# The closing gate and norm stage: products of p moved ahead, weight rounding on GpSimd, output scaling on VectorE

### What does this kernel compute?

```python
mix = jnp.concatenate([pool_out, conv_out], axis=-1) @ w_out[i]
h = layer_norm(DN_ALPHA * x + mix, ln1_g[i], ln1_b[i])              # (1, 1024, 1024) float32
moe = hierarchical_moe(h, ...)                                      # 32 experts, two for each token
y = layer_norm(DN_ALPHA * h + moe, ln2_g[i], ln2_b[i])
ple = (p[i] @ w_ple_proj[i]) * jax.nn.sigmoid(y @ w_ple_gate[i])    # p: (1024, 256)
x = layer_norm(DN_ALPHA * y + ple, ln3_g[i], ln3_b[i])
```

### Which lines change?

The products of p with the projection are made for all tiles ahead of the first gate product, and ScalarE copies each into the space that x held (`xh`). p is loaded in one transfer. GpSimd rounds all ten weight rows, each as its transfer has landed; before it rounded four and ScalarE six, after all had landed. The rows of h have a place of their own, part of it over the projection's weights. The gate products alternate between two pairs of banks, and the transposes of the next tile stand between the two halves of a tile's products. The output is scaled and shifted by VectorE in two operations, for every tile as before for the last alone. The last tile is finished and stored in halves. The 24 groups of warming matmuls ahead of the stage are gone.

```diff
-        h01 = [at(f"h01{t}", [P, D], f32, RING + SLOT + GU + 8192 + t * 4096) for t in range(2)]
+        hq = [at(f"hq{j}", [P, D], f32, RING + SLOT + GU + 8192 + j * 4096) for j in range(2)]
+        hq_rest = at("hq_rest", [P, 4, D], f32, RING + GU)
+        pa = at("pa", [P, TT, DP], f32, RING + 2 * SLOT + 24576)
...
+            sp.wait_ge(down_done, loaded(1))
+            sp.wait_ge(part_in[SLOTS - 1][4], REST - 16)
+            sp.dma_start(wpr[:, :, :], w_ple_proj[0].rearrange("(k q) n -> q k n", q=P)).then_inc(part_in[0][4], 16)
+            sp.wait_ge(part_in[SLOTS - 1][5], REST - 16)
+            load_gate(0)
+            sp.wait_ge(gu_done, loaded(3))
+            sp.wait_ge(part_in[0][4], REST)
+            sp.dma_start(pa[:, :, :], p[0].rearrange("a (t q) n -> q (a t) n", q=P)).then_inc(p_in, 16)
+            sp.wait_ge(part_in[0][0], REST)
+            load_gate(1)
+            sp.wait_ge(p_in, 16)
+            load_gate(2)
+            sp.wait_ge(part_in[0][1], REST)
+            load_gate(3)
...
+            sp.wait_ge(ple_done, TT)
+            sp.wait_ge(yp_in[0], 32)
+            sp.wait_ge(yp_in[1], 32)
+            sp.dma_start(h_tile(2), h_tiles[:, 2, :]).then_inc(h_again[0], 16)
+            sp.dma_start(hq_rest[:, 1:4, :], h_tiles[:, 3:6, :]).then_inc(h_again[1], 16)
...
-            for k in range(POOL_HIGHS):
+            for k in range(KP + KC):
+                pool.wait_ge(ple_landed(k), REST)
...
-            def scale_shift(t, b, _):
-                pool.wait_ge(n3_ready, t + 1)
-                nc.gpsimd.tensor_tensor(ob[b][:, :], ob[b][:, :], g3[:, :], MUL).then_inc(m3_ready, 1)
-                pool.wait_ge(m3_ready, t + 1)
-                nc.gpsimd.tensor_tensor(ob[b][:, :], ob[b][:, :], b3[:, :], ADD).then_inc(o_ready, 1)
...
+            def keep_product(t):
+                act.wait_ge(ple_done, t + 1)
+                nc.scalar.activation(xh[:, t, :].rearrange("q (c n) -> q c n", c=2), ple_banks(t), CP).then_inc(pr_ready, 1)
...
+            scale_h(0)
+            scale_h(1)
+            for t in range(3):
+                keep_product(t)
+                high_p(t + 2)
...
+            high_y(0)
+            keep_y(0)
+            keep_product(6)
+            deviation2(1)
+            keep_product(7)
+            scale_h(2)
+            for t in range(TT):
+                if t:
+                    deviation3(t - 1)
+                gate_half(t, 0)
+                if t + 1 < TT:
+                    high_y(t + 1)
+                    keep_y(t + 1)
+                if t + 2 < TT:
                     deviation2(t + 2)
-                if at_least >= 1:
-                    gate_half(t - 1, 1, first=(at_least == 1))
-                    deviation3(t - 1)
-
-            for t in range(2):
-                scale_h(t)
-            for t in range(2):
-                deviation2(t)
-            pairs(act, last_tile)
-            for c in range(2):
-                gate_half(TT - 1, c)
+                if t + 3 < TT:
+                    scale_h(t + 3)
+                gate_half(t, 1)
...
-                V.tensor_tensor(z3[:, :], sg3[:, :], bank(5, 2), MUL).then_inc(ln3_own, 1)
+                V.tensor_tensor(z3[:, :], sg3[:, :], xh[:, t, :], MUL).then_inc(ln3_own, 1)
...
+                V.scalar_tensor_tensor(ob[b][:, :], z3[:, :], mv3[:, 0:1], g3[:, :], SUB, MUL).then_inc(ln3_own, 1)
                 dve.wait_ge(sd3_ready, t + 1)
-                dve.wait_ge(var3_ready, t + 1)
-                V.reciprocal(sd3[:, 0:1], sd3[:, 0:1]).then_inc(ln3_own, 1)
-                if at_least >= 2:
-
-                    dve.wait_ge(o_stored[b], (t - b) * 8)
-                if at_least == TT - 1:
-                    dve.wait_ge(ln3_in, 32)
-                    V.scalar_tensor_tensor(ob[b][:, :], z3[:, :], mv3[:, 0:1], g3[:, :], SUB, MUL).then_inc(n3_ready, 1)
-                    dve.wait_ge(ln3_own, n + 4)
-                    dve.wait_ge(n3_ready, TT)
-                    dve.wait_ge(o_ready, TT - 1)
-                    V.scalar_tensor_tensor(ob[b][:, :], ob[b][:, :], sd3[:, 0:1], b3[:, :], MUL, ADD).then_inc(o_ready, 1)
...
+            def finish_last():
+                t, b = TT - 1, (TT - 1) % 2
+                n = t * 4
+                for c in range(2):
+                    cols = slice(c * 512, (c + 1) * 512)
+                    dve.wait_ge(sig3_ready, 2 * t + c + 1)
+                    own(V.tensor_tensor(z3[:, cols], sg3[:, cols], xh[:, t, cols], MUL))
+                    dve.wait_ge(y_kept, t + 1)
+                    own(V.tensor_tensor(z3[:, cols], h_tile(t)[:, cols], z3[:, cols], ADD))
+                    V.bn_stats(st3[:, c, :], z3[:, cols]).then_inc(ln3_own, 1)
+                statistics3(t, n + 2)
+                dve.wait_ge(o_ready, t - 1)
+                dve.wait_ge(o_stored[b], (t - b) * 8)
+                for c in range(2):
+                    cols = slice(c * 512, (c + 1) * 512)
+                    V.scalar_tensor_tensor(ob[b][:, cols], z3[:, cols], mv3[:, 0:1], g3[:, cols], SUB, MUL).then_inc(ln3_own, 1)
+                dve.wait_ge(sd3_ready, t + 1)
+                V.reciprocal(sd3[:, b:b + 1], sd3[:, b:b + 1]).then_inc(n3_ready, 1)
+                dve.wait_ge(ln3_own, n + 4)
+                dve.wait_ge(n3_ready, t + 1)
+                dve.wait_ge(o_ready, t)
+                for c in range(2):
+                    cols = slice(c * 512, (c + 1) * 512)
+                    V.scalar_tensor_tensor(ob[b][:, cols], ob[b][:, cols], sd3[:, b:b + 1], b3[:, cols], MUL, ADD).then_inc(o_ready, 1)
...
+            for k in range(KP):
+                low3(k)
+            split_p(0)
+            split_p(1)
+            for k in range(KP, KP + 3):
+                low3(k)
+            split_p(2)
+            for k in range(KP + 3, KP + 6):
+                low3(k)
+            split_p(3)
+            for k in range(KP + 6, KP + KC):
+                low3(k)
+            split_p(4)
+            dve.wait_ge(ln2_in, 32)
+            residual(0, 0)
+            split_p(5)
+            normalise2(0, 0)
+            split_p(6)
+            split_p(7)
+            residual(1, 1)
+            low_y(0)
+            normalise2(1, 1)
+            for t in range(TT):
+                if t + 2 < TT:
+                    residual(t + 2, t % 2)
+                if t:
+                    finish_tile(t - 1, (t - 1) % 2)
+                if t + 1 < TT:
+                    low_y(t + 1)
+                if t + 2 < TT:
+                    normalise2(t + 2, t % 2)
...
-            keep_warm(24, 5)
-            pe.wait_ge(wgl_ready, KC + KP)
...
+            def ple(t):
+                pe.wait_ge(ptl_ready, t + 1)
+                if t == 0:
+                    pe.wait_ge(wgl_ready, KP)
+                if t >= 2:
+                    pe.wait_ge(pr_ready, t - 1)
+                for c in range(2):
+                    cols = slice(c * 512, (c + 1) * 512)
+                    for k in range(KP):
+                        ins = passes(ple_banks(t)[:, c, :], pTh[t % 2][:, k, :], pTl[t % 2][:, k, :], wph[:, k, cols], wpl[:, k, cols], k == 0, k == KP - 1)
+                ins.then_inc(ple_done, 1)
...
-                for c in range(2):
-                    cols = slice(c * 512, (c + 1) * 512)
-                    for k in range(KP):
-                        ins = passes(bank(5 + c), pTh[b][:, k, :], pTl[b][:, k, :], wph[:, k, cols], wpl[:, k, cols], k == 0, k == KP - 1)
-                ins.then_inc(ple_done, 1)
-
-            def last_tile(t, b, at_least):
-                turn(t, b, at_least)
-                if at_least >= 1:
-                    gate(t - 1, 1 - b, at_least - 1)
-
-            pairs(pe, last_tile)
-            gate(TT - 1, 1, TT - 1)
+                    if c == 0 and at_least < TT - 1:
+                        turn(t + 1, 1 - b, at_least + 1)
...
+            turn_p(0)
+            turn_p(1)
+            for t in range(6):
+                ple(t)
+                turn_p(t + 2)
+            pe.wait_ge(ptl_ready, TT)
+            pe.wait_ge(y_ready, ((pe_blocks + 1) >> 1) * 2 + 1)
+            turn(0, 0, 0)
+            ple(6)
+            ple(7)
+            pe.wait_ge(wgl_ready, KC + KP)
+            pe.wait_ge(pr_ready, TT)
+            pairs(pe, gate)
```

More of the change, by code:

```diff
@@ L242, in build_block @@
         b3 = scratch("b3", [P, D])
-        pt = [scratch(f"pt{b}", [P, DP]) for b in range(2)]
         pTh = [scratch(f"pTh{b}", [P, KP, P], f32r) for b in range(2)]
@@ L251, in build_block @@
         mv3 = scratch("mv3", [P, 2])
-        sd3 = scratch("sd3", [P, 2])
+        sd3 = scratch("sd3", [P, 3])
         ps = ctx.enter_context(nc.psum_tensor("ps", [P, 8, 512], f32))
@@ L347, in build_block @@
         y_spare = sem("y_spare")
-        ple_in = sem("ple_in")
-        wgh_ready = sem("wgh_ready")
+        pt_done = sem("pt_done")
+        ptl_ready = sem("ptl_ready")
+        pr_ready = sem("pr_ready")
+        pth_ready = sem("pth_ready")
         wgh_pool = sem("wgh_pool")
```

(142 more changed lines are left out.)

64 lines of the change are left out of this document (24 added, 40 removed).

### Where does the old version spend its time?

How to read it: one execution, slowest core, us unless ns; L and a number is a source line. 1 busy time by engine, 2 the same in 40 slices (tenths; PEclk the granted TensorE clock), 3 DMA queues, 4 the chain that set the end, 5 groups by cost and what they waited for, 6 DMA issues and landing times.

```text
span 1032.4 us, 24750 instructions
## 1 busy us (share of the span) xinstructions
PE 905.0 (88%) x9592; PEld 638.2 (62%) x9592; DVE 478.8 (46%) x782; ACT 257.2 (25%) x401; POOL 319.9 (31%) x374
## 2 busy tenths in 40 slices
PE   5999999799998788897979987799894999599995
PEld 3887777368885456565646544476552674388774
DVE  4299999984445412211212111122121124799864
ACT  4146354641111011110101110011110114165652
POOL 3096595800000222222212221122221224333531
PEclk9999999899997999989989999999999999699998
DMA  8211500562149599999999999999999987813211
GB/s 243 82 42 42 183 1 1 210 270 110 41 176 413 217 396 405 418 415 400 414 419 403 406 417 409 418 419 416 398 412 412 396 349 257 310 60 121 69 56 44
DMA packets 72251, 275.37 MB, mean 267 GB/s; under 512 B 11500, under 2 KB 35112, under 8 KB 47536
## 3 DMA queue, kind: packets, MB, share of 16 engines
q1 hardware_dynamic: 50192, 246.43, 59.8%
q0 software_dynamic: 6624, 17.29, 5.0%
q10 hardware_dynamic: 15360, 10.51, 3.2%
HBM read 257.66 MB, written 23.07 MB: 272 GB/s over the span
## 4 chain that ended last, share of the span: by engine, by line
DMA 47%; PE 28%; DVE 17%; issue 5%; ACT 1%; POOL 1%; SPq 0%; POOLq 0%; ACTq 0%; DVEq 0%
DMA gu_w<-in_w_gate_dram 20%; DMA gu_w<-in_w_up_dram 19%; PE ps L379 7%; PE ps L381 6%; PE ps L380 6%; DVE ps L1114 6%; DMA wd_w<-in_w_down_dram 4%; PE ps L1642 3%; DMA wcs<-in_w_in_dram 2%; DMA xh<-h_dram 2%; DVE xh L1386 1%; PE ps L1582 1%; PE ps L1656 1%; DVE yt L1388 1%; DVE diag L1083 1%
## 5 line engine op out<-in xcount | busy, mean ns | idle before, releaser
L1642 PE MATMUL ps<-gu_w,hTb 128*32 128x256 f32 x5056 | 312.2, 392 | 69.0 <-DMA gu_w<-in_w_up_dram 43.0
L1642 PEld LDWEIGHTS ps<-gu_w,hTb 128*32 128x32 f32 x5056 | 192.0, 113 | 177.2 <-issue 98.2
L1308 DVE STREAM_TRANSPOSE hTb<-hcur 128x256 f32<-128x256 f32 x80 | 52.6, 657 | 343.5 <-PE ps L1642 338.6
L1656 PE MATMUL ps<-wd_w,aT 128*32 128x256 f32 x2528 | 160.4, 382 | 0.0
L1656 PEld LDWEIGHTS ps<-wd_w,aT 128*32 128x32 f32 x2528 | 98.4, 111 | 43.4 <-issue 2.2
L1114 DVE SCALAR_TENSOR_TENSOR ps<-uT,prm,ps 128x512 f32<-128x512 f32 x184 | 122.3, 748 | 0.0
L727 POOL COPY gidx<-gtab 128x1 int32 (+1 forms) x82 | 15.1, 184 | 343.1 <-DVE hTb L1308 303.4
L953 ACT ACTIVATE sg<-ps 128x128 f32<-128x128 f32 x81 | 22.6, 279 | 340.9 <-PE ps L1642 336.2
L732 POOL DMA_INDIRECT hblk<-h_dram,gidx x82 | 84.0, 1024 | 71.2 <-POOL hcur L760 68.7
L379 PE MATMUL ps<-xTh,wch 128*128 128x512 f32 x192 | 78.0, 406 | 4.3 <-DVE wcl L1052 4.3
L380 PE MATMUL ps<-xTl,wch 128*128 128x512 f32 x192 | 75.4, 392 | 0.0
(11 more groups left out here) (224 smaller groups left out, 1181.1 us busy)
## 6 DMA issues: line engine op xcount, KB each, us to landing
wd_w<-in_w_down_dram SPq DMA_DIRECT2D x64, 1024.0 KB, 8.2
gu_w<-in_w_gate_dram SPq DMA_DIRECT2D x64, 1024.0 KB, 8.1
gu_w<-in_w_up_dram SPq DMA_DIRECT2D x64, 1024.0 KB, 8.5
y_dram<-yb ACTq DMA_DIRECT2D x320, 32.0 KB
wcs<-in_w_in_dram SPq DMA_DIRECT2D x12, 512.0 KB, 4.1
xh<-in_x_dram SPq DMA_DIRECT2D x4, 1024.0 KB, 10.2
wor<-in_w_out_dram SPq DMA_DIRECT2D x4, 1024.0 KB, 8.3
xh<-in_x_dram SPq DMA_DIRECT2D x2, 2048.0 KB, 7.8
```

The lines of the kernel that those rows point to most:

```text
L1308: V.transpose(hTb[:, :, :], hcur[:, :].rearrange("q (i k) -> q k i", k=KC)).then_inc(hbt_ready, 1)
L1642: ins = T.matmul(ps[j * BT:(j + 1) * BT, 0, 0:2 * FQ].rearrange("q (a n) -> q a n", a=2), hTb[:, k, :], gu_w[s][:, :, k, j * FQ:(j + 1) * FQ],
L1656: ins = T.matmul(ps[j * BT:(j + 1) * BT, 3, 0:DQ], aT[:, k, :], wd_w[s][:, k, j * DQ:(j + 1) * DQ], start=(k == 0), stop=(k == KF - 1))
```

### How fast was the old version?

| what | value |
|---|---|
| time, median of 3 runs | 1035.56 us (1034.95 to 1035.84) |
| the profiled execution's own time | 1034.51 us |
| its span | 1032.4 us |
| TensorE busy | 905.0 us (88%) |
| VectorE busy | 478.8 us (46%) |
| GpSimd busy | 319.9 us (31%) |
| ScalarE busy | 257.2 us (25%) |

### What happened to the run time?

New time over old: 0.9849, so faster.

The kernel after takes 1020.39 us (median of four runs, 1015.64 to 1021.50), the kernel before 1035.26 us on the same chip. The ratio is 0.9849, with an interval of 0.9816 to 0.9881: 1.5% faster. That is 14.9 us between the medians and 15.6 us by the ratio. Timed once more beside the experiments, the kernel after stood at 0.9837 (0.9797 to 0.9877) of the kernel before. The profiled execution took 1021.50 us, with a span of 1019.6 us.

The account below looks back on a forecast made before the run. VectorE was taken to set the closing stage's pace, with TensorE close behind. Gains of 11 us in the loop, 5 us at the end and 1 to 5 us at the start, given as 17 to 22 us, led to 1015 us, range 1007 to 1025.

Parts of the forecast that it names:

- A tile of VectorE's of 15.4 us instead of 16.95 us: Closing stage: VectorE's sum of some 15.3 us, gaps included, would make a tile cost about 15.4 us, down from 16.95 us.
- 16.95 us less 2.1 and 0.4 us plus 1.76 us: VectorE's tile: 2.1 us less stretched residual, 0.4 us less subtraction on p's split, 1.76 us more for two fused output passes.
- TensorE's own turn: Closing stage, per tile: TensorE loses 12 of 60 matmuls, 2.8 us, and has about 13.5 us left.
- Still set by VectorE, 1.6 us less a tile, 11 us over seven tiles: Closing stage's loop: VectorE still sets the tile's time, each tile 1.6 us shorter, 11 us over seven tiles.
- the reason given first for VectorE's gain: Closing stage: removing GpSimd's two output passes takes about 2.1 us of VectorE's stretched residual away per tile.
- 5 us at the end: Last tile's chain: p's product, 2.8 us, leaves the path; halving hides another 2 us of VectorE's work and part of the store.
- The third tile 1 to 5 us earlier: Stage's start: h's transfer waits for all products of p but is shorter, so the third tile comes 1 to 5 us earlier.
- The late products of p at the low clock: Stage's start: TensorE will have idled before the last two products of p and will run them at the low clock.
- The sum: Whole kernel: the gains of loop, end and start together were given as 17 to 22 us.
- the start: Start of the closing stage: the third tile, which waited for h until 900.9 us, expected 1 to 5 us earlier.
- the loop's term: Closing stage's loop: 1.6 us less a tile, 11 us over seven tiles.

### Why was the prediction right, and where it was wrong?

**The main cause.** In the kernel before, TensorE set the end of the closing stage. From its first gate product (898.5 us) to its last (1018.8 us) lay 120.3 us, of which it paused for only 5.2 us, and the last product of p and the last tile's finish came behind. The change shortens this path by 17.4 us, 12.8 us between the gate products (120.3 to 107.5 us) and 4.6 us behind them (13.6 to 9.0 us), and gives 1.4 us back ahead of them.

- The bare work on p is 7.6 us of it. With 12 matmuls a tile put back on TensorE in the kernel after, where no result waits for them, the stretch between the gate products grew by 4.8 us. They took 19.0 us of TensorE's time there; the other 14.2 us fell into time that TensorE lost in the kernel after anyway, as VectorE had become the limit. The last product of p, 12 steps of 0.23 us, is 2.8 us of the tail.
- TensorE's pauses are 5.2 us. With the output moved to VectorE and nothing else changed, the kernel before lost them and came to 115.1 us, the least that TensorE could do with its work as it was. With 12 matmuls a tile and GpSimd's passes both put back into the kernel after, TensorE still ran without a pause, in 112.4 us. So the rest of the change (p's split and transposes ahead of the loop, the new order, two pairs of banks) is enough to remove the pauses too; no run tells these parts from each other.
- The step from 115.1 to 112.3 us is 2.8 us. The slow first matmuls are 1.7 us of it: the first turn of the kernel before took 16.5 us, the next ones without a pause 14.8 us. For the rest, the transposes of p between the products are the likely reason; no run isolated them.
- The last 1.8 us, in the tail, are put down to finishing the last tile in halves, by the difference of the traces alone.

**A tile of VectorE's of 15.4 us instead of 16.95 us: right in size, not in its sum.** It measured 15.05 us, and the residual, VectorE's first operation on a tile, fell from 3.4 to 1.28 us as forecast. But 16.95 us less 2.1 and 0.4 us plus 1.76 us is 16.2 us. The rest is time that VectorE had stood waiting for ScalarE, 1.48 us in the measured tile before and 0.40 us after; the forecast dropped it without saying so. TensorE's own turn was forecast at 13.5 us. Without a pause it took 14.8 us in the kernel before; with the work on p gone its shortest turns took 11.9 and 12.2 us.

**"Still set by VectorE, 1.6 us less a tile, 11 us over seven tiles": the reason is wrong, and that the size came out near the 12.8 us is luck.** The stretched residual stood in four tiles of the kernel before, not in seven. From the third tile's residual to the last tile's VectorE gained 5.25 us (74.16 to 68.91 us), and moving the output to VectorE, with nothing else changed, made the kernel before 5.2 us faster. The larger part is TensorE's. VectorE's last residual began 121.7 us behind the last expert block before and 118.5 us after. Only 3.2 of the 16.0 us of the stage had been won by then; 12.8 us came behind it, 56.1 us to the end before against 43.3 us after. There the kernel before had TensorE's backlog to work off, 60 matmuls a tile and a last product of p, and VectorE waited 8.2 us for it in the last tile alone:

```profile
976.26 1.27 DVE L1386 SCALAR_TENSOR_TENSOR xh<-yp,wts,xh 128x1024 f32<-128x1024 f32 x1
...
1022.10 1.22 DVE L1349 TENSOR_TENSOR z<-sg,ps 128x1024 f32<-128x1024 f32 x1 [8.21 <-PE ps L381]
```

VectorE's tile of 15.05 us became the limit only once TensorE had less to do. TensorE's first two turns show what its lighter load could give, 11.9 and 12.2 us; the third to the sixth last as long as VectorE's tile, and TensorE loses 9.3 us to waits. And GpSimd's passes, the reason given first for VectorE's gain, turned out small: put back into the kernel after, they cost 3.5 us by the trace (1.6 us in the loop, 1.9 us in the last tile), and nothing when TensorE was full.

**5 us at the end: right.** It measured 4.6 us, 2.8 us of it the product of p; 2 us and part of the store had been forecast for the halves, and 1.8 us are left for them.

**The third tile 1 to 5 us earlier: wrong, the step that failed in size and sign.** Its residual began at 907.34 us instead of 902.10 us. Of these 5.2 us, 3.2 us were there before the stage began; 2.0 us lie in the stage (49.6 us behind the last block instead of 47.6 us). Part of that is scatter: in the five traces with ScalarE's order as in the kernel after it was 45.7 to 49.6 us. The prediction looked at the transfer of h and the late products of p, and left out the order on ScalarE. The scaling of the first tiles of h, which waits for a transfer, had come to stand ahead of work that VectorE needs. It held VectorE up for 7.89 us and TensorE, which waited for VectorE, for 6.19 us. With that scaling moved three products later, the first residual came 22.9 us after the last expert block instead of 26.3 us, the first gate product 5.6 us earlier, and the stage took 156.3 us instead of 161.9 us; by the measured times that kernel was 2 to 3 us faster, with intervals that overlap. The third tile's residual then came 44.1 us behind the last block: 3.4 us earlier than in the kernel before, as forecast. The Trainium skill, page "PSUM — Partial Sum Buffer", section "Engine vs sequencer instructions", says that the queues of ScalarE, VectorE and GpSimd are strict FIFO. The trace agrees, with VectorE idle for 7.89 us and TensorE for 6.19 us behind one transfer that ScalarE waited for.

**The late products of p at the low clock: right.** TensorE had paused 2.2 us before the first transposes, and the products behind them went at steps of 0.43 us until 897.7 us, then at 0.23 us: the clock's two levels, 1.2 and 2.4 GHz.

```profile
893.72 1.17 PE L1797 MATMUL ps<-ident,yt 128*128 128x128 f32 x8 [2.20 <-DVE pTl L1378]
894.54 0.78 PE L382 MATMUL ps<-wph,pTh 128*128 128x512 f32 x1
```

**The sum.** The parts, 11, 5 and 1 to 5 us, add up to 17 to 21 us and not to the 17 to 22 us that were given; 1015 us was forecast for the time. 14.9 us came by the medians and 15.6 us by the ratio, and 1020.4 us, inside the range of 1007 to 1025 us. The term that was off is the start; the loop's term was near by luck.

### What carries over to other kernels?

When two engines are both near full in a loop, find out which has the backlog behind the last turn. There the time is won or lost, and a shorter turn of the other engine doesn't show until the first has room. Work that doesn't depend on the loop's data can be taken out ahead of it, where the engines wait for transfers: here all products of p went there, and the first gate product came only 1.4 us later. When work is moved ahead, read each engine's new order for a wait on a transfer that stands before something another engine needs.

### What was not expected of the hardware?

In these traces it depended on VectorE's operation whether a GpSimd pass slowed it. Against passes of 2.4 us, VectorE's residual, with two tensors in SBUF as inputs, took 3.29 to 3.47 us instead of 1.28 us. A product of two such tensors, 1.22 us when free, took 2.92 us in the kernel after with GpSimd's passes put back. A subtraction with one input in PSUM took 1.23 us under such a pass, as without one, and the statistics their usual 1.28 us. The Trainium skill, "GPSIMD Engine Reference", section "Specifications", states contention with VectorE instructions that have two SBUF inputs; these times agree with it.

TensorE's waits for VectorE are not all alike. In the kernel after, behind a pause of 3.3 us at 938.88 us the granted clock of the window of 940 to 950 us was 0.83, and steps took 0.43 us until 945.7 us:

```profile
940.00:950.00 10.00, 7.79 (x30) 6.36 (x31) 9.41 (x13) 7.46 (x8) 0.46 (x1) 0.83 0.35 119
```

Behind the pause of 3.4 us at 968.92 us it was much the same, with a granted clock of 0.83 from 970 to 980 us. After pauses of 1.8 us at 955.5 us and 1.7 us at 985.6 us steps stayed at 0.23 us. But a long pause didn't always bring the low clock: in the kernel with ScalarE's scaling of h moved behind three products of p, the steps behind a pause of 3.3 us at 931.24 us stayed at 0.23 us, and the granted clock was 1.00:

```profile
930.00:940.00 10.00, 7.05 (x32) 5.52 (x31) 9.31 (x14) 9.36 (x11) 0.00 (x0) 1.00 0.54 187
```

It cost nothing here, as VectorE set the pace: that trace has one slow stretch where the kernel after has two, and both took 107.5 us between the gate products.

One and the same transfer, h of the first tiles, let ScalarE start its scaling 13.9 to 16.4 us behind the last block in the four traces in which the scaling had its old place and its wait ended with the transfer. A wait on a transfer at the head of an in-order engine also carries the transfer's scatter into the time. It isn't all of the scatter: in the trace with both the extra matmuls and GpSimd's passes the scaling began after 13.0 us, and the first gate product still came after 43.9 us, later than the 42.3 us of another.
